# A hybrid decoder step on 8 cores: the array's halves take a block's columns instead of its rows

### What does this kernel compute?

```python
z = rmsnorm(x, g_attn) @ w_in        # gq gk gv gr ga1 | fq fk fv ff | gate_a gate_b
o_gla = gla(gq, gk, gv, log_sigmoid(ga1 @ a2 + b) / 16)      # gated linear attention, 4 heads
o_fox = fox(fq, fk, fv, log_sigmoid(ff + b))                 # softmax attention with decay, 8 heads
o_gla = rmsnorm(o_gla) * g_gla_norm * silu(gr)
merged = sigmoid(gate_a) * (o_gla @ w_pa) + sigmoid(gate_b) * (o_fox @ w_pb)
x = x + merged @ w_o
h = rmsnorm(x, g_ffn)
y = rmsnorm(x + (silu(h @ w_gate) * (h @ w_up)) @ w_down, g_final)
```

### What does the change do?

Each block unit now runs four products of 256 columns: both row tiles go, one after the other, into the same partial sum, and the array's two halves take two halves of the columns. A finished block is [104, 256], with partitions 0 to 39 and 64 to 103 holding different columns of the same tokens, and needs no adding. The host reorders the weights' columns for it (`SPLIT`). Gates, merge, residual, SwiGLU and the last norm are done on that form, token by token, with the root of the mean as one number per partition; two transposes turn a block only where features must be on the partitions: 5 blocks of q and r, 4 of the merge, 4 of the residual, 11 of the SwiGLU product. x comes ahead of all weights, the own tokens' x once more token by token (`x_tokens`), and the final gain spread over tokens. The plan starts with keys 0 and 1 and spreads the others wider; the ring has 16 buffers.

```diff
-RAW = 17
+RAW = 16
+WIDE = BLOCK // 2
 def plan():
-    units = []
+    units = [("key", n, i) for i in range(2) for n in range(2)]
-    blocks(8)
-    for n, after in enumerate((4, 4, 6, 10, 8)):
-        key(n)
-        blocks(after)
-    values("gv", 0)
-    key(5)
-    blocks(4)
-    values("gv", 1)
-    for n, after in zip(range(6, KEYS), (7, 7, 7, 7, 7, 0)):
-        key(n)
-        blocks(after)
-    units += list(own)
+    blocks(18)
+    key(2)
+    blocks(8)
+    key(3)
+    blocks(16)
+    values("gv", 0)
+    key(4)
+    blocks(6)
+    values("gv", 1)
+    blocks(4)
+    for n, after in zip(range(5, KEYS), (7, 7, 7, 7, 7, 8, 0)):
+        key(n)
+        blocks(after)
+    left = list(own)
+    units += left[:-8]
     for g in range(GROUPS):
         values("fv", g)
+    units += left[-8:]
...
+UPS = range(J_FFN + 1, JOBS, 2)
+TURNED = [*range(J_GATE_A), *range(J_PB, J_FFN), *UPS]
...
 # SyncE
             for c in range(4):
                 sp.dma_start(x_raw[:, 4 * c:4 * c + 4, :], xT[:, 4 * c:4 * c + 4, :]).then_inc(on[f"x_landed_{c}"], 16)
-                load(2 * c)
-                load(2 * c + 1)
             sp.dma_start(narrow_w, w_narrow).then_inc(on["narrow_landed"], 16)
-            for u in range(8, UNITS):
+            for u in range(UNITS):
                 load(u)
...
 # TensorE
                     for m in range(2):
                         x = operand(n, 2 * i + m)
-                        done = add(sums_of(2 + n % 2, m), x, weights(BLOCK * m, BLOCK), start=i == 0, stop=i == parts_of(n) - 1)
+                        for s in range(2):
+                            done = add(sums_of(2 + n % 2, s), x, weights(BLOCK * m + WIDE * s, WIDE), start=i == 0 and m == 0,
+                                       stop=i == parts_of(n) - 1 and m == 1)
...
-            def turn_job(j):
-                for m in range(TILES):
-                    last = add(turned(j)[:, m, :], tok[:, j % 2, P * m:P * m + P], rule(R_ADD, MINE, PAIR), start=True, stop=True)
-                return last
+            def turn_block(tokens):
+                for e in range(2):
+                    last = turn(bank(TURN, P * e, PAIR), tokens[:, P * e:P * e + P], PAIR)
+                return last
...
 # ScalarE and VectorE, a gate, the merge and a SwiGLU block
+                        act.activation(exps[0:PAIR, j % 2, :], result, ACT.Exp, scale=rstd_tok[0:PAIR, 5:6]).then_inc(on["block_copied"], 1)
+                        dve.reciprocal(gates[:, j - J_GATE_A, :], e).then_inc(on["gate_ready"], 1)
+                        dve.tensor_tensor(merged_tok[:, b, :], result, gates[:, b, :], ALU.mult).then_inc(on["block_taken"], 1)
+                        act.activation(silu_g[:, 0, :], result, ACT.Silu, scale=rms[:, 0, 1:2]).then_inc(on["block_copied"], 1)
+                        dve.scalar_tensor_tensor(out=hidden_tok[:, b % 2, :], in0=result, scalar=rms[:, 0, 1:2], in1=silu_g[:, 0, :],
+                                                 op0=ALU.mult, op1=ALU.mult).then_inc(on["block_taken"], 1)
...
 # the end, for each of the four blocks of the down projection
-                        act.activation(tok[0:MINE, (JOBS + m) % 2, :], sums_of(DOWN_BANKS[m], 0), ACT.Copy
-                                       ).then_inc(on["down_copied"], 1)
-                        dve.tensor_copy(tok[HALF:PAIR, (JOBS + m) % 2, :], sums_of(DOWN_BANKS[m], 1)).then_inc(on["down_rest_copied"], 1)
-                        link(dve.tensor_tensor(x_own[:, tiles, :], x_own[:, tiles, :], turned(JOBS + m), ALU.add))
+                        dve.tensor_tensor(resid[:, m, :], sums(DOWN_BANKS[m]), resid[:, m, :], ALU.add).then_inc(on["y_scaled"], 1)
+                        squared = act.activation(squares[:, m, :], resid[:, m, :], ACT.Square, accum_out=sums_sq[:, 1, m:m + 1])
+                        scaled_y = dve.tensor_tensor(final[:, m, :], resid[:, m, :], gain_final[:, m, :], ALU.mult)
...
-RESULTS = {"yT": (P, KT, MINE), ...
+RESULTS = {"y": (PAIR, NBLOCK, WIDE), ...
```

More of the change, by code:

```diff
@@ L83, in plan @@
 def plan():
-    own = iter([("block", j, i) for j in range(J_PA) for i in range(parts_of(j))])
-    units = []
+    own = iter([("block", j, i) for j in range(J_PB) for i in range(parts_of(j))])
+    units = [("key", n, i) for i in range(2) for n in range(2)]
     def blocks(n):
@@ L127, with turned_until, by_vector, turned_read @@
 AFTER = 8
-AT_NARROW = JOB_END[J_GQ]
-AT_SUM = AT_NARROW + 1
-AT_JOIN = AT_SUM + 2
+UPS = range(J_FFN + 1, JOBS, 2)
+TURNED = [*range(J_GATE_A), *range(J_PB, J_FFN), *UPS]
+def turned_until(job):
+    return sum(j <= job for j in TURNED)
+def by_vector(job):
+    return job < J_GATE_A or J_OUT <= job < J_FFN
+def turned_read(job):
+    if by_vector(job):
+        return "turned_taken", sum(j <= job and by_vector(j) for j in TURNED)
+    return "turned_copied", sum(j <= job and not by_vector(j) for j in TURNED)
+def sums_read(job):
+    if job < J_PA:
+        return "block_copied", job + 1
+    if job < J_FFN:
+        return "block_taken", job - J_PA + 1
+    b = (job - J_FFN) // 2
+    if (job - J_FFN) % 2 == 0:
+        return "block_copied", J_PA + b + 1
+    return "block_taken", J_FFN - J_PA + b + 1
+AT_NARROW = 0
+AT_SUM = 1
+AT_JOIN = 3
 AT_ZA = AT_JOIN + 2
[L134 to L137, removed]
+AT_SUMS = AT_ZA + 8
+AT_FOX_SUMS = AT_SUMS + 6
+AT_TOK = AT_SUMS + 4
+AT_QK = KEY_END[GH - 1] + 1
 AT_Y = AT_QK + 4
 AT_GLA = GV_END[1] + 4
-AT_LOGITS = [max(KEY_END[GH + 3] + 3, AT_GLA + 4), KEY_END[KEYS - 1] + 3]
-AT_Y_FOX = AT_LOGITS[1] + 8
-AT_FOX = [end + 4 for end in FV_END]
+AT_LOGITS = [max(KEY_END[GH + 3] + 3, AT_GLA + 4), KEY_END[KEYS - 1] + 2]
+AT_Y_FOX = AT_LOGITS[1] + 7
+AT_FOX = [end + 3 for end in FV_END]
 R_M = 0
@@ L277, in hybrid_step, with features, late @@
         gla_stat = sb("gla_stat", [P, 3, 2])
[L278 to L285, removed]
-            return area[:, at:at + n * TILES * MINE].rearrange("p (k t) -> p k t", t=MINE)
[L288 to L291, removed]
+        gates = sb("gates", [PAIR, 2 * NBLOCK, WIDE])
+        resid = sb("resid", [PAIR, NBLOCK, WIDE])
+        exps = sb("exps", [P, 2, WIDE])
+        exps_r = exps[:, :, 0:TILES * MINE].rearrange("p a (k t) -> p a k t", t=MINE)
+        tok = sb("tok", [PAIR, 2, WIDE])
+        def features(at, n):
+            return area[:, at:at + n * TILES * MINE].rearrange("p (k t) -> p k t", t=MINE)
+        merged_tok = area[0:PAIR, 0:NBLOCK * WIDE].rearrange("p (n v) -> p n v", n=NBLOCK)
+        merged = features(NBLOCK * WIDE, 4)
+        hidden = [features(NBLOCK * WIDE + (4 + n) * TILES * MINE, 1) for n in range(2)]
+        scaled = features(NBLOCK * WIDE + 6 * TILES * MINE, 4)
+        def late(at, n):
+            return y_flat[0:PAIR, at * WIDE:(at + n) * WIDE].rearrange("p (n v) -> p n v", n=n)
+        gain_final, final, hidden_tok, silu_g, product, squares = (
+            late(at, n) for at, n in ((0, 4), (4, 4), (8, 2), (10, 1), (11, 1), (12, 4)))
+        sums_sq = sb("sums_sq", [PAIR, 2, NBLOCK])
+        rms = sb("rms", [PAIR, 2, 3])
         rstd_x = sb("rstd_x", [P, T])
-        rstd_tok = sb("rstd_tok", [P, 4])
+        rstd_tok = sb("rstd_tok", [P, 6])
         lf_rows = sb("lf_rows", [FH, T])
@@ L325, in bank3, with turned, sums_of, sums @@
             return psum[0:rows, b, a:a + m * n].rearrange("p (m n) -> p m n", m=m)
[L327 to L332, removed]
+        def turned():
+            return bank3(TURN, 0, TILES, HALF)[:, :, 0:MINE]
+        def sums_of(b, s, n=MINE):
+            return psum[HALF * s:HALF * s + n, b, 0:WIDE]
+        def sums(b):
+            return psum[0:PAIR, b, 0:WIDE]
         def strip(n, rows=32):
@@ new lines, in jobs @@
+                    result = sums(2 + j % 2)
+                    if j < J_GATE_A:
+                        act.wait_ge(on["units_done"], JOB_END[j] + 1)
+                        if j == 0:
+                            act.wait_ge(on["banks_ready"], 1)
+                        if j >= 2:
+                            act.wait_ge(on["block_turned"], turned_until(j - 2))
+                        act.activation(tok[:, j % 2, :], result, ACT.Copy).then_inc(on["block_copied"], 1)
+                    elif j < J_PA:
+                        act.wait_ge(on["units_done"], JOB_END[j] + 1)
+                        if j >= J_GATE_A + 2:
+                            act.wait_ge(on["gate_ready"], j - J_GATE_A - 1)
+                        else:
+                            act.wait_ge(on["r_scaled"], 4)
+                        act.activation(exps[0:PAIR, j % 2, :], result, ACT.Exp, scale=rstd_tok[0:PAIR, 5:6]).then_inc(on["block_copied"], 1)
+                    elif J_OUT <= j < J_FFN:
+                        b = j - J_OUT
+                        act.wait_ge(on["block_taken"], sums_read(j)[1])
+                        squared = act.activation(squares[:, b, :], resid[:, b, :], ACT.Square, accum_out=sums_sq[:, 0, b:b + 1])
+                        if b == NBLOCK - 1:
```

(150 more changed lines are left out.)

258 lines of the change are left out of this document (80 added, 178 removed).

### What does the profiler show before the change?

One profiled execution on the slowest core, in us unless ns is written; L12 is line 12 of the kernel. 1 busy time (PEld: TensorE's weight loads), 2 busy tenths in 40 slices (PEclk: granted clock), 3 DMA queues, 4 the chain that ended last, 5 costly groups with the idle time before them and its releaser, 6 DMA issues.

```text
span 845.4 us, 8536 instructions; the slowest of 8 cores (838.8 to 845.4 us)
## 1 busy us (share of the span) xinstructions
PE 693.7 (82%) x3597; PEld 266.6 (32%) x3597; DVE 92.2 (11%) x231; ACT 79.2 (9%) x167; POOL 15.6 (2%) x29
## 2 busy tenths in 40 slices
PE   5899999999999999977777677777777677767775
PEld 1456574546655544411111111111111111101112
DVE  1322202022112220100100000000000000000004
ACT  3122000010001111100010000000000000000002
POOL 2300000000000000000000000000000000000000
PEclk8799999999999999999999999999999999999997
DMA  8999877999999899999999999999999999999991
GB/s 253 334 333 338 264 220 227 340 328 298 287 343 332 257 292 344 311 343 322 339 329 340 329 331 341 330 338 328 332 330 332 333 328 332 331 339 332 327 336 68
DMA packets 72821, 263.99 MB, mean 312 GB/s; under 512 B 8431, under 2 KB 8687, under 8 KB 72656
## 3 DMA queue, kind: packets, MB, share of 16 engines
q1 hardware_dynamic: 71136, 258.47, 93.4%
q0 software_dynamic: 1216, 3.59, 1.3%
q10 hardware_dynamic: 432, 1.40, 0.5%
HBM read 262.18 MB, written 1.25 MB: 312 GB/s over the span
## 4 chain that ended last, share of the span: by engine, by line
DMA 56%; PE 41%; DVE 1%; SPq 1%; issue 0%; ACT 0%; DVEq 0%
PE banks L933 40%; DMA weights_raw<-in_w_gate_up 32%; DMA weights_raw<-in_w_down 15%; DMA weights_raw<-in_w_out 7%; DMA weights_raw<-in_w_gq 2%; PE banks L936 1%; SPq L354 1%; SPq L357 1%; DVE area L720 0%; DVE c_rows L694 0%; DVE c_rows L693 0%; DVE tok L876 0%; DVE fox_rows L686 0%; DVE x_tok L710 0%; DVE x_own L883 0%
## 5 line engine op out<-in xcount | busy, mean ns | idle before, releaser
L933 PE MATMUL banks<-weights_raw,area 128*40 128x512 f32 x1184 | 313.7, 613 | 127.5 <-DMA weights_raw<-in_w_gate_up 76.9
L933 PEld LDWEIGHTS banks<-weights_raw,area 128*40 128x40 f32 x1184 | 47.7, 115 | 368.1 <-DMA weights_raw<-in_w_gate_up 223.3
L933 PE MATMUL banks<-weights_raw,x_in 128*40 128x512 f32 (+2 forms) x608 | 138.9, 626 | 11.7 <-DMA weights_raw<-in_w_gq 11.7
L933 PE MATMUL banks<-x_in,weights_raw 128*128 128x264 f32 x384 | 90.4, 393 | 0.0
L933 PEld LDWEIGHTS banks<-x_in,weights_raw 128*128 128x128 f32 x384 | 72.7, 192 | 18.5 <-issue 6.6
L552 ACT ACTIVATE tok<-banks 104x512 f32<-104x512 f32 x47 | 28.0, 596 | 421.9 <-PE banks L933 421.9
L933 PEld LDWEIGHTS banks<-rules,tok 104*128 104x128 f32 x408 | 50.5, 194 | 38.6 <-issue 38.5
L933 PE MATMUL banks<-rules,tok 104*128 104x40 f32 x408 | 55.7, 287 | 1.7 <-DVE tok L876 1.7
L933 PEld LDWEIGHTS banks<-weights_raw,x_in 128*40 128x40 f32 (+2 forms) x608 | 27.6, 114 | 67.4 <-issue 43.6
L933 PE MATMUL banks<-weights_raw,y 128*32 128x128 f32 (+2 forms) x416 | 29.7, 317 | 0.0
L832 DVE TENSOR_TENSOR area<-banks,area 128x160 f32<-128x160 f32 x11 | 3.6, 325 | 238.0 <-PE banks L933 238.0
(11 more groups left out here) (214 smaller groups left out, 218.0 us busy)
## 6 DMA issues: line engine op xcount, KB each, us to landing
weights_raw<-in_w_gate_up SPq DMA_DIRECT2D x176, 512.0 KB, 19.1
weights_raw<-in_w_down SPq DMA_DIRECT2D x88, 512.0 KB, 19.1
weights_raw<-in_w_gates SPq DMA_DIRECT2D x64, 512.0 KB, 8.0
weights_raw<-in_w_fox SPq DMA_DIRECT2D x48, 512.0 KB, 9.4
weights_raw<-in_w_gla SPq DMA_DIRECT2D x32, 512.0 KB, 8.7
weights_raw<-in_w_out SPq DMA_DIRECT2D x32, 512.0 KB, 18.9
weights_raw<-in_w_pa SPq DMA_DIRECT2D x16, 512.0 KB, 11.2
weights_raw<-in_w_pb SPq DMA_DIRECT2D x16, 512.0 KB, 17.7
```

Of the source, the lines that this page charges most:

```text
L933: return pe.matmul(out, lhsT, rhs, start=start, stop=stop, skip_group_check=True)
```

### How long did it take before?

| | us |
|---|---|
| time, 3 runs | 850.19, 874.37, 871.52 (median 871.52) |
| time of the profiled execution | 847.17 |
| its span, slowest core (core 1) | 845.4 |
| spans of the 8 cores | 838.8 to 845.4 |
| TensorE busy | 693.7 (82%) |
| VectorE, ScalarE, GpSimd busy | 92.2, 79.2, 15.6 |
| moved by DMA | 263.99 MB, mean 312 GB/s |
| chain that ended last, DMA / TensorE | 56% / 41% |

### What was predicted before the run?

TensorE bounds the kernel until about 340 us, then weights at some 333 GB/s. Gains of 20 us ahead of the merge and 5 at the end, minus 4.5, take lowest time 850 to 830; predicted 829 us, range 814 to 847.

### Did it help?

The edit saved 3.2% of the run time.

| | before | after |
|---|---|---|
| lowest time, us | 846.85 | 820.86 |
| median of all runs, us | 860.86 | 821.46 |
| profiled execution's span, us | 845.4 | 819.0 |
| moved by DMA, MB | 263.99 | 265.14 |
| mean GB/s over the span | 312 | 324 |

The ratio of after to before is 0.9681, 95% interval 0.9646 to 0.9715: faster by 3.2%.

The account below looks back on a forecast made before the run.

Parts of the forecast that it names:

- What bounds the kernel: Whole kernel: TensorE full and transfers pausing at full buffers before about 340 us, 31 us short; afterwards weights at some 333 GB/s.
- Turns, 11 us: Ahead of the merge: 5 of 13 turns stay, with two transposes instead of four products; 14 us become about 3.
- The start, 9 us: Kernel start: with x first, keys can begin near 10 us; 9 us gained at the reduced clock.
- A unit of blocks costs the same: Block units on TensorE: four products of half the width hold the same columns, so still 0.86 us a unit.
- The strongest way to the other side: Full stage: doubled matmuls and weight loads cost TensorE 0.15 us a unit, 15 us over a hundred units; profile near 840.
- The SwiGLU blocks' turns buy nothing: SwiGLU blocks: removing their turns gains nothing, since TensorE waits for weights there.
- The end, 5 us: From last weights to the end, 13.4 us: without copy, turn and cross-tile sums, 5 us less.
- More bytes, 3 us, and one buffer, 1.5 us: Costs against the gain: x_tokens, final gain and wider y, 0.95 MB or 3 us of transfers; one buffer less, 1.5 us.
- The keys' new places I give nothing by themselves: Order of units in the plan: the keys' new places were given no gain by themselves.
- the sum of 20 us: Whole kernel: 20 us gained ahead of the merge and 5 at the end, minus 4.5; 845.4 becomes 825.

### Why was the prediction right, and where it was not?

The kernel became 3.2% faster (ratio 0.9681, 0.9646 to 0.9715). **The main cause is that TensorE's work ahead of the last point at which the ring of weight buffers stood full became less, began earlier and was put in a better order.** In the kernel before the transfers fell short of their rate by some 31 us in the first 315 us while TensorE was nearly always busy; after the change by some 4. Three parts of the change made that, each undone by itself in the changed kernel (821.5 us): with the turns' products put back it took 830.1 us (8.6 more), with the old spacing of the keys 832.0 (10.5 more), with the old start, x between the weights and blocks ahead of keys, 829.3 (some 8 more, one run). Against them stand 1.15 MB more, by estimate 3.5 us at 333 GB/s, and one buffer less. The last 3 to 7 us of gain lie in the end.

Point by point:

- **What bounds the kernel.** The prediction took TensorE as the limit ahead of about 340 us, by way of a full ring, and the weights behind it. That held. In the changed kernel TensorE is still full up to some 330 us and still sets how late the transfers are.
- **Turns, 11 us.** Right in kind, somewhat too large: 11.4 us of such products cost 8.6 us when put back (7.7 by the lowest times, 10.9 in the spans of the two profiles). For each unit take the time at which TensorE is done with it, less 1.574 us for every unit ahead of it. By the median of the cores the highest of these numbers rose by 11.2 us, and the one that the steady stage keeps by 9.1. Where the other 2 us go is not shown.
- **The start, 9 us.** The whole old start costs 8 us, in one run. The size was right, the way to it only in part. The first key began at 16.28 us and not near 10, since its weights landed only then. On the other side TensorE did not run at the reduced clock that the prediction counted with: in 20 to 40 us the slowest core was granted 1.00, where the kernel before had 0.66 and stood idle for 4 us in between. With the loads between the parts of x put back alone, the clock there was 0.57 and the kernel took 833.2 us. How much of the 8 us is clock was not tried.
- **A unit of blocks costs the same.** The prediction expected four products of half the width to take what two took. Seven such units in a row took 6.21 us before and 6.24 after (rows in the last part). The strongest way to the other side, 0.15 us more a unit, didn't happen.
- **The SwiGLU blocks' turns buy nothing.** TensorE's busy time fell from 693.7 to 667.4 us, all of it behind 340 us, in the stage that waits for weights. From 500 us on 100 us of span hold 67 to 68 us of work instead of 71 to 73, and the transfers run at 329 to 333 GB/s as before. No run tried them apart.
- **The end, 5 us.** 13.4 us from the last weights to the end became 8.2. No run tried the end by itself.
- **More bytes, 3 us, and one buffer, 1.5 us.** 1.15 MB instead of 0.95, by estimate 3.5 us. No run took the bytes out or gave the buffer back, so neither price is measured. By the numbers of the turns above, the one that the steady stage keeps lies 17 us under the highest one with 17 buffers, and only 10 to 14 us under it with 16. One transfer of 1.57 us of that loss follows from the count of buffers; what makes the rest stays open.
- **The step that failed: "The keys' new places I give nothing by themselves".** The order is the largest single part. With the old spacing of the keys alone the changed kernel took 10.5 us more, and in the kernel before the wide order alone took 7.8 us off (846.7 to 838.9). The prediction gave no reason for setting it at nothing. Moved work is the same work, but what counts is the time at which a unit is done less 1.57 us for each unit ahead of it in the list. Blocks cost TensorE some 0.87 us and pay for 1.57 us of transfers; keys cost 3.7 us a unit. By taking the 16 units of the first merge product ahead of the values, the plan let the last key end 16 units later in the list, and with it the softmax branch's products, 16 us of TensorE work in eight steps between units. 16 x (1.57 - 0.87) = 11 us, against 10.1 to 10.5 measured. All of it could be read from the diff and from TensorE's rows. The diff also moves those merge blocks, which the prediction didn't mention.

So the sum of 20 us was short: 8.6 + 10.5 + 8 + 5.2 - 3.5 is 29, against 26.4 in the profiles; three of the terms share one maximum and need not add, and one buffer less is not in it. The forecast of 829 was 7.5 us too high. Some 3 us of that are its starting point, a lowest time of 850 where a fourth run showed 846.85. In the span it forecast 825 and 819.0 was measured. With the missing 11 us the forecast would have been 818, 3.5 too low: turns and start, each a little large, covered part of the term that was left out, and that is luck.

### What carries over to other kernels?

Where loads run through a ring ahead of an engine, don't compare sums of work: for each unit write down when the engine is done with it, less the transfer time of all units ahead of it in the list; the highest value is the place that sets the end, here more than 500 us later, and cheap units ahead of it are worth the difference between transfer and work each. An engine that is 100% busy in two traces can hold up the transfers in one and not in the other. Give the first, dear units the data that they need before anything else is loaded: a delay at the start of a stage without gaps arrives whole.

### What did the runs show of the hardware?

Products of 256 columns on the two halves of the array, twice as many with twice the weight loads, run at the rate of 512 columns. Timeline of the kernel before, seven units in a row:

```profile
230.17 6.21 PE L933 MATMUL banks<-weights_raw,x_in 128*40 128x512 f32 x28
```

and of the kernel after:

```profile
229.78 6.24 PE L955 MATMUL banks<-weights_raw,x_in 128*40 128x256 f32 x56
```

The weight-load row is in use for 125.5 us instead of 47.7 on the later units, under the products. The Trainium skill, page "TensorEngine Tiling (Array Packing)", section "Instruction Overhead", puts about 60 cycles of overhead on each matmul and advises against splitting a dimension that is small already. The seven units hold 14 products before and 28 after, and each is two records here. Added to each of the 14 further products, 60 cycles at 2.4 GHz would be an estimate of 0.35 us in that row, 0.7 us if it were added to each record; the trace shows 0.03 us. It agrees with the same section's line that one column takes as long as 60, a floor that 256 columns lie above.

In the profile of the changed kernel all four cores of one die were granted 0.81 in 300 to 400 us, after more than 200 us at 0.96 to 1.00 with TensorE 100% busy. The four cores of the other die kept 1.00, and so did the slowest core of the kernel before. Short stretches of 5 to 10 us of cores 0 and 2, between 305 and 455 us, show the same 0.81 and not a change between 0.50 and 1.00, the two levels of 1.2 and 2.4 GHz; what sets it is not shown. TensorE had done the 176 units ahead of the second merge product at 325.4 to 327.5 us on that die and at 321.0 to 323.4 on the other. No time was lost by it: the transfers went on at 326 to 336 GB/s, and the cores ended at 816.9 to 819.0 and at 817.3 to 818.9 us.

Token by token, a block is 104 partitions x 256 elements instead of 128 x 160, and the operations that read it grow with the elements: the reciprocal of a gate block takes 1753 ns instead of 1153, 14.0 us for eight instead of 9.2. VectorE is busy for 10% of the span and has 0% of the chain that ended last, so it costs nothing here.
